# The down projection of a feed-forward layer in seven half-size products, the sample rows plain beside four of them

### What does this kernel compute?

```python
h = rmsnorm(x, norm_ffn_g)
gt, ffn_buf_new = causal_dwconv(h @ w_gate, ffn_buf, ffn_conv_w)
x = x + (jax.nn.silu(gt) * (h @ w_up)) @ w_down      # 640 x 2816 @ 2816 x 1024
```

### What does the change do?

The prompt's 512 x 2816 by 2816 x 1024 product is split in halves in all three dimensions and made of seven products p1 to p7 of 256 x 1408 by 1408 x 512. Each is worked in six units of two k-tiles (the last of one): 42 units. The sums of activation quarters are made by VectorE, the sums of weight quarters by GpSimd. A finished product stays in two PSUM banks; p6 goes on top of p1, p4 on p7 and p3 on p5, so that some banks are added to `xres` more than once. The 128 sample rows are multiplied plainly, as a third row tile of p1, p2, p5 and p3. Weights come in 512 KB pieces through six slots; p7 and p5 load two pieces for each unit.

```diff
+        SLAB = 4096
+        ROOM_A, ROOM_B = R5 + 3328, at_cb + 2 * 2688
+        dn_raw_at = [R2 + SLAB * n for n in (0, 1, 2, 4, 5, 10)]
+        dn_hi_at = [R2 + SLAB * n for n in (6, 7, 8, 9)] + [ROOM_A]
+        dn_lo_at = [R2 + SLAB * 3, ROOM_B - SLAB, R2 + SLAB * 11, ROOM_A + SLAB, ROOM_A + 2 * SLAB]
+        dn_raw = [at(f"dn_raw{n}", [P, 2, 512], o) for n, o in enumerate(dn_raw_at)]
+        dn_hi = [at(f"dn_hi{n}", [P, 2, 512], o, F32R) for n, o in enumerate(dn_hi_at)]
+        dn_lo = [at(f"dn_lo{n}", [P, 2, 512], o, F32R) for n, o in enumerate(dn_lo_at)]
...
+        LEFT = 2 * 384 * 4
+        left_at = [R0 + 2 * LEFT * n for n in range(2)] + [R1 + 2 * LEFT * n for n in range(6)] + [EARLY + 2 * LEFT * n for n in range(2)]
+        left_hi = [at(f"left_hi{n}", [P, 2, 384], o, F32R) for n, o in enumerate(left_at)]
+        left_lo = [at(f"left_lo{n}", [P, 2, 384], o + LEFT, F32R) for n, o in enumerate(left_at)]
+        left_raw = [at(f"left_raw{n}", [P, 2, 384], o + LEFT) for n, o in enumerate(left_at)]
...
+        DN_K = FT // 2
+        DN_STEPS = (DN_K + 1) // 2
+        DN_ORDER = ("p1", "p7", "p6", "p2", "p5", "p4", "p3")
+        DN_UNITS = [(p, u) for p in DN_ORDER for u in range(DN_STEPS)]
+        DN_N = len(DN_UNITS)
+        DN_QUARTERS = {"p1": ((0, 0),), "p7": ((1, 1), (0, 1)), "p6": ((0, 0),), "p2": ((1, 0),), "p5": ((0, 1), (0, 0)),
+                       "p4": ((1, 0),), "p3": ((1, 1),)}
+        DN_LOADS = [(n, q) for n, (p, _) in enumerate(DN_UNITS) for q in range(len(DN_QUARTERS[p]))]
+        DN_SAMPLES = {"p1": 0, "p2": 1, "p5": 0, "p3": 1}
+        DN_SUMS = [n for p in ("p7", "p6", "p5", "p4") for n, (q, _) in enumerate(DN_UNITS) if q == p]
+        DN_ADDS = {"p1": ((0, 0),), "p7": ((1, 1),), "p6": ((0, 1), (1, 0), (1, 1)), "p2": ((0, 0),), "p5": ((1, 1),),
+                   "p4": ((1, 0),), "p3": ((0, 1),)}
+        DN_SAMPLE_ADDS = {"p1": 1, "p2": 0, "p3": 1}
...
+        def dn_slot(n, q):
+            return dn_raw[dn_load(n, q) % len(dn_raw)][:, 0:dn_k(DN_UNITS[n][1]), :]
...
+        def dn_source(n):
+            p, u = DN_UNITS[n]
+            return dn_sum[u][:, 0:dn_k(u), :] if p in ("p7", "p6", "p4") else dn_slot(n, 0)
...
+        def dn_weights(t, n):
+            return t[n % len(t)][:, 0:dn_k(DN_UNITS[n][1]), :]
+        def left_slot(t, n):
+            return t[n if n < 2 else 2 + (n - 2) % (len(t) - 2)][:, 0:dn_k(DN_UNITS[n][1]), :]
+        def left_free(eng, n):
+            if n >= 2 + len(left_at) - 2:
+                passed(eng, ("dn", n - len(left_at) + 2))
+            elif n >= 2:
+                filled(eng, UP_LAST)
...
+        def left_source(n):
+            p, u = DN_UNITS[n]
+            if p == "p7":
+                return left_slot(left_raw, n)[:, :, 0:256]
+            return act_part(*{"p1": (0, 0), "p6": (0, 0), "p2": (0, 1), "p5": (1, 0), "p4": (1, 1), "p3": (0, 1)}[p], u)
...
-            def ready_a(h, k):
-                pe.wait_ge(s["alo_ready"], FT * h + k + 1)
-            def left_a(h, k):
-                return act_slots(FT * h + k)
-            down("dn", 0, B_DN[0], left_a, NT, ready_a)
-            down("dn", 1, B_DN[1], left_a, NT, ready_a)
...
+            DN_BANKS = {"p1": (x0, x1, s0), "p7": (z0, z1), "p6": (x0, x1), "p2": (y0, y1, s0), "p5": (x0, x1, s1),
+                        "p4": (z0, z1), "p3": (x0, x1, s1)}
...
+            def dn_product(p):
+                fresh = p in ("p1", "p7", "p2", "p5")
+                banks = DN_BANKS[p]
+                for t, b in enumerate(banks):
+                    if p != "p3" or t < 2:
+                        hold(("dn", p, t), b)
+                    else:
+                        use["dn", p, t] = use["dn", "p5", t]
+                mine = [n for n, (q, _) in enumerate(DN_UNITS) if q == p]
+                groups = [[n] for n in mine] if p != "p3" else [[n] for n in mine[:-2]] + [mine[-2:]]
+                for group in groups:
+                    for n in group:
+                        pe.wait_ge(s["dn_lo_ready"], n + 1)
+                        pe.wait_ge(s["left_lo_ready"], n + 1)
+                    for t, b in enumerate(banks):
+                        tt = slice(t * P, (t + 1) * P)
+                        begins = fresh and not (p == "p2" and t == 2)
+                        for n in group:
+                            hi, lo = left_slot(left_hi, n), left_slot(left_lo, n)
+                            wh, wl = dn_weights(dn_hi, n), dn_weights(dn_lo, n)
+                            for kk in range(dn_k(DN_UNITS[n][1])):
+                                opens = begins and n == mine[0] and kk == 0
+                                T.matmul(bank[b][:, :], hi[:, kk, tt], wh[:, kk, :], start=opens, stop=False, skip_group_check=True)
+                                T.matmul(bank[b][:, :], hi[:, kk, tt], wl[:, kk, :], start=False, stop=False, skip_group_check=True)
+                                ins = T.matmul(bank[b][:, :], lo[:, kk, tt], wh[:, kk, :], start=False, stop=True, skip_group_check=True)
+                        ended = group[-1] == mine[-1] and not (p == "p5" and t == 2)
+                        if ended:
+                            done(ins, ("dn", p, t))
+                    for n in group:
+                        if ended:
+                            ends["dn", n] = ("bank", ("dn", p, len(banks) - 1))
+                    if not ended:
+                        step(ins, ("dn", group[0]))
+            for p in DN_ORDER:
+                dn_product(p)
...
+            for at_load, (n, q) in enumerate(DN_LOADS):
+                ring_n = len(dn_raw)
+                if at_load < ring_n:
+                    passed(sp, gu_block(*(("up", FT // 2 - 2), ("up", FT // 2 - 2), ("gate", FT // 2 - 1), ("up", FT // 2 - 1),
+                                          ("up", FT // 2 - 1), ("up", FT // 2 - 1))[at_load]))
+                else:
+                    m, mq = DN_LOADS[at_load - ring_n]
+                    if m in DN_SUMS and not (DN_UNITS[m][0] == "p5" and mq == 0):
+                        sp.wait_ge(s["dn_sums"], DN_SUMS.index(m) + 1)
+                    else:
+                        sp.wait_ge(s["dn_lo_ready"], m + 1)
+                p, u = DN_UNITS[n]
+                r, c = DN_QUARTERS[p][q]
+                k = DN_K * r + 2 * u
+                D(dn_slot(n, q), A["w_down"][k * P:(k + dn_k(u)) * P, 512 * c:512 * c + 512].rearrange("(k p) c -> p k c", p=P))\
+                    .then_inc(s[f"dn_loaded{at_load % ring_n}"], 16)
+                if at_load == 8:
+                    passed(sp, ("dn", 1))
                     sp.wait_ge(s["rows_kept"], 16)
                     D(xres[:, :, :], kept).then_inc(s["rows_back"], 16)
...
+            def dn_sums(n):
+                p, u = DN_UNITS[n]
+                total = dn_sum[u][:, 0:dn_k(u), :]
+                for q in range(len(DN_QUARTERS[p])):
+                    dn_loaded(pool, n, q)
+                if p == "p7":
+                    ins = G.tensor_tensor(total, dn_slot(n, 0), dn_slot(n, 1), ALU.subtract)
+                elif p == "p6":
+                    pool.wait_ge(s["dn_lo_ready"], DN_UNITS.index(("p7", u)) + 1)
+                    ins = G.tensor_tensor(total, total, dn_slot(n, 0), ALU.add)
+                elif p == "p5":
+                    ins = G.tensor_tensor(dn_slot(n, 0), dn_slot(n, 0), dn_slot(n, 1), ALU.subtract)
+                else:
+                    pool.wait_ge(s["dn_lo_ready"], DN_UNITS.index(("p6", u)) + 1)
+                    ins = G.tensor_tensor(total, dn_slot(n, 0), total, ALU.subtract)
+                ins.then_inc(s["dn_sums"], 1)
+            evacuated(pool, UP_LAST)
+            for n in DN_SUMS:
+                dn_sums(n)
...
+            def dn_weights_hi(n):
+                dn_source_ready(e, n)
+                if n >= len(dn_hi):
+                    passed(e, ("dn", n - len(dn_hi)))
                 else:
-                    passed(e, gu_block("gate", SEVEN["gate"][-1]))
-                evacuated(e, (("up", k // 2), k % 2, 0))
-                evacuated(e, (("up", k // 2), k % 2, 1))
-                V(act_slots(n)[0], act[:, k, :], ACT.Copy).then_inc(s["ahi_ready"], 1)
+                    passed(e, gu_block(*(("gate", FT // 2 - 1) if n < 2 else ("up", FT // 2 - 1))))
+                if n == 4:
+                    evacuated(e, UP_LAST)
+                V(dn_weights(dn_hi, n), dn_source(n), ACT.Copy).then_inc(s["dn_hi_ready"], 1)
+            def left_parts_hi(n):
+                p, u = DN_UNITS[n]
+                left_free(e, n)
+                if p == "p1":
+                    for k in range(2 * u, 2 * u + dn_k(u)):
+                        for h in range(2):
+                            evacuated(e, (("up", k // 2), k % 2, h))
+                elif p == "p7":
+                    e.wait_ge(s["left_sums"], u + 1)
+                elif p == "p6":
+                    e.wait_ge(s["left_sums2"], u + 1)
+                elif p == "p3":
```

(189 more changed lines are left out.)

### What did one profiled run look like?

The page is one execution under the profiler, slowest core; times in us unless marked ns, Lnnn a source line. Parts: engine busy times, 40 slices in busy tenths (PEclk is TensorE's granted clock), DMA queues, the critical chain, the costliest instruction groups (busy, mean ns, idle before and its releaser), DMA issues.

```text
span 963.7 us, 16627 instructions
## 1 busy us (share of the span) xinstructions
PE 950.2 (99%) x6807; PEld 857.7 (89%) x6807; DVE 647.5 (67%) x1083; ACT 441.5 (46%) x807; POOL 166.9 (17%) x195
## 2 busy tenths in 40 slices
PE   8999999999999999999999999999999999999998
PEld 7899888999998877879878999999999999888887
DVE  7627788777756454672555899999999999435321
ACT  6623454548443334564564264444444446323310
POOL 0231101103562332000000232222222220000000
PEclk9999999999999999999999999999999999999999
DMA  8724152121103136243750522222222223513121
GB/s 298 236 69 142 50 171 88 45 91 50 44 3 97 37 133 199 104 153 109 251 187 2 196 91 86 88 88 89 88 88 89 88 88 105 188 28 126 58 106 54
DMA packets 73819, 103.69 MB, mean 108 GB/s; under 512 B 2576, under 2 KB 53904, under 8 KB 73360
## 3 DMA queue, kind: packets, MB, share of 16 engines
q1 hardware_dynamic: 73744, 102.63, 32.2%
HBM read 92.27 MB, written 10.35 MB: 106 GB/s over the span
## 4 chain that ended last, share of the span: by engine, by line
PE 92%; DVE 3%; ACT 2%; issue 1%; DMA 1%; POOL 0%; SPq 0%; ACTq 0%; DVEq 0%
PE bank L1176 8%; PE bank L1178 8%; PE bank L1177 8%; PE bank L519 7%; PE bank L521 7%; PE bank L520 7%; PE bank L492 6%; PE bank L460 6%; PE bank L494 5%; PE bank L493 5%; PE bank L813 2%; PE bank L545 2%; PE bank L547 2%; PE bank L546 2%; PE bank L574 1%
## 5 line engine op out<-in xcount | busy, mean ns | idle before, releaser
L2102 DVE TENSOR_TENSOR wlo<-wraw,whi 128x2048 fp32r<-128x2048 f32 (+1 forms) x56 | 126.1, 2251 | 103.3 <-ACT whi L1560 94.6
L1560 ACT ACTIVATE whi<-wraw 128x2048 fp32r<-128x2048 f32 (+1 forms) x58 | 109.3, 1885 | 98.8 <-PE bank L521 72.8
L492 PE MATMUL bank<-hhi,whi 128*128 128x320 f32 x352 | 114.3, 325 | 0.0
L494 PE MATMUL bank<-hhi,wlo 128*128 128x320 f32 x352 | 109.4, 311 | 0.0
L493 PE MATMUL bank<-hlo,whi 128*128 128x320 f32 x352 | 109.3, 311 | 0.0
L492 PEld LDWEIGHTS bank<-hhi,whi 128*128 128x128 f32 x352 | 66.8, 190 | 9.9 <-issue 9.4
L493 PEld LDWEIGHTS bank<-hlo,whi 128*128 128x128 f32 x352 | 66.8, 190 | 1.2 <-issue 1.2
L494 PEld LDWEIGHTS bank<-hhi,wlo 128*128 128x128 f32 x352 | 66.7, 189 | 0.0
L519 PE MATMUL bank<-whi,hhi 128*128 128x512 f32 x150 | 58.4, 389 | 0.0
L520 PE MATMUL bank<-wlo,hhi 128*128 128x512 f32 x150 | 58.4, 389 | 0.0
L521 PE MATMUL bank<-whi,hlo 128*128 128x512 f32 x150 | 58.3, 389 | 0.0
(11 more groups left out here) (483 smaller groups left out, 2663.7 us busy)
## 6 DMA issues: line engine op xcount, KB each, us to landing
wraw<-in_w_in SPq DMA_DIRECT2D x13, 1024.0 KB, 5.7
wraw<-in_w_gate SPq DMA_DIRECT2D x11, 1024.0 KB, 5.3
wraw<-in_w_up SPq DMA_DIRECT2D x11, 1024.0 KB, 5.3
wraw<-in_w_down SPq DMA_DIRECT2D x10, 1024.0 KB, 5.1
kTs<-in_cache_sb_k SPq DMA_DIRECT2D x8, 512.0 KB, 4.5
vraw<-in_cache_sb_v SPq DMA_DIRECT2D x8, 512.0 KB, 5.0
wraw<-in_w_mix_out SPq DMA_DIRECT2D x4, 1024.0 KB, 6.0
kmT<-in_cache_mem_k SPq DMA_DIRECT2D x8, 512.0 KB, 6.2
```

Of the source, the lines that this page charges most:

```text
L492: T.matmul(o, wh[:, k, cs], hhi[:, k, hs], start=(k == 0), stop=False)
L494: ins = T.matmul(o, wl[:, k, cs], hhi[:, k, hs], start=False, stop=(k == KD - 1))
L1560: V(wv(whi, i), wv(wraw, i), ACT.Copy).then_inc(s["w_hi_ready"], 1)
L2102: V.tensor_tensor(wv(wlo, i), wv(wraw, i), wv(whi, i).bitcast(F32), ALU.subtract)\
```

### How long did it take before?

| | |
|---|---|
| time, three executions | 963.49, 965.02, 965.22 us (median 965.02) |
| span of the profiled execution | 963.7 us |
| busy: PE / DVE / ACT / POOL (GpSimd) | 950.2 / 647.5 / 441.5 / 166.9 us |
| granted TensorE clock, mean | 0.998 of full speed |
| PE's share of the chain that ended last | 92% |

### What happened to the run time?

The kernel now needs 1.7% more time.

| | time, median us | ratio to before, 95% interval |
|---|---|---|
| before, same comparison | 964.4 | |
| after | 981.0 | 1.0172 [1.0159, 1.0185] |

The change makes the kernel 16.6 us slower. The profiled execution took 980.03 us and has a span of 978.3 us.

The account below looks back on a forecast made before the run. TensorE was taken to bound the down projection, busy through all 149.80 us. 965.0 less 15.0 for 66 matmuls plus 7 of waiting gave 957.0 us, with 951.5 to 963.5 holding it 8 times in 10.

Parts of the forecast that it names:

- 66 matmuls fewer are worth 15.0 us: Down projection: 594 matmuls against 660, each 0.227 us, all on TensorE's path, so 15.0 us saved.
- the tail: After the down projection's matmuls: the 3.3 us that follow TensorE's work were to stay as they were.
- VectorE needs 4.0 us for a unit of p7: In p7: low parts, one sum for this unit and two for p6 cost VectorE 4.0 us; TensorE's unit takes 2.7.
- the term of 7 us of waiting: From p7 to p6's start: TensorE waits about 7 us for VectorE, added to the forecast; little waiting after.
- The read-back of the residual rows delays p7's second unit: The rows' 9.8 us read queues between that unit's two pieces; its sum is ready near 833 us, as p1 ends.
- p6 starts near 855 us after about 7 us of waiting: Start of p6: near 855 instead of 848 us, from VectorE's 4.0 us per p7 unit and 2 us of bank adds.
- The way to slower: GpSimd and VectorE slow side by side, p7, p6, p4 each wait 6 us or more, clock falls; near 969 us; slower 0.07.

### Why was the prediction wrong?

The main cause: GpSimd's sums of weight quarters and VectorE's two-operand work lock each other out. With GpSimd kept busy for as long, but only writing, the changed kernel takes 958.8 us in place of 981.0. That is 22.3 us, more than the 15.0 us that the seven products save.

**66 matmuls fewer are worth 15.0 us: held.** Matmuls at the full clock still start 0.227 us apart, and the tail is 3.2 us where it was 3.3.

**VectorE needs 4.0 us for a unit of p7: this step failed.** The price was put together from operations timed one by one in the profile of before (1.23 us for 1,024 elements, 0.69 for 512) and GpSimd's 1.44 us for 512, and each engine was taken to keep its rate beside the other. It doesn't. Beside GpSimd's fills the unit took 3.7 us; beside real sums, 12.6 us for p7's second unit, 8.0 for the third. In the predicted sum it is the term of 7 us of waiting, in whose place 31.6 us came (981.0 over 964.4 less 15.0). An operation of 0.69 us took up to 2.89 us, as it stood still until GpSimd's sum of 2.7 us was through. VectorE's rates had been read in the down projection of before, where GpSimd was idle. Beside each other the two stood in the up projection, and these are its timelines, GpSimd's and then VectorE's:

```profile
737.00 1.30 POOL L1528 TENSOR_TENSOR traw_up<-wraw 128x512 f32<-128x512 f32 x1 [19.32 <-PE bank L1178]
738.26 1.30 POOL L1529 TENSOR_TENSOR wraw<-wraw 128x512 f32<-128x512 f32 x1
```

```profile
737.14 0.49 DVE L2662 TENSOR_TENSOR bank<-u,bank 128x320 f32<-128x320 f32 x1
737.67 0.49 DVE L2659 TENSOR_TENSOR act<-act,bank 128x320 f32<-128x320 f32 x1
738.07 0.49 DVE L2662 TENSOR_TENSOR bank<-u,bank 128x320 f32<-128x320 f32 x1
```

GpSimd's sums ran there beside VectorE operations that each had one operand in a PSUM bank, and neither lost anything. But the same profile also shows the lock-out, and the prediction passed over it:

```profile
563.75 2.55 POOL L1529 TENSOR_TENSOR wraw<-wraw 128x512 f32<-128x512 f32 x1
...
588.87 2.75 POOL L1528 TENSOR_TENSOR traw_up<-wraw 128x512 f32<-128x512 f32 x1 [17.56 <-PE bank L1178]
```

```profile
562.76 9.90 DVE L2635 TENSOR_TENSOR slo<-sraw,shi 128x1280 fp32r<-128x1280 f32 x4
...
574.79 1.75 DVE L2654 TENSOR_TENSOR tlo_up<-traw_up,thi_up 128x1536 fp32r<-128x1536 f32 x1
...
588.70 1.76 DVE L2654 TENSOR_TENSOR tlo_gate<-traw_gate,thi_gate 128x1536 fp32r<-128x1536 f32 x1
```

With both operands in SBUF, VectorE's subtractions of 1,280 elements took 2.5 us each beside sums, when the longer one of 1,536 took 1.75 with GpSimd idle; the sums beside them took 2.4 to 2.6 us in place of 1.30. The 1.44 us itself is a mean of nine sums of 1.30 and the one of 2.75, which began beside such a subtraction. In the changed down projection all of VectorE's cuts and sums have both operands in SBUF. The Trainium skill states the rule, in "SBUF — State Buffer", section "Who interferes with whom": a VectorE instruction with two SBUF inputs contends with a GpSimd instruction that reads SBUF, but not with one that only writes it, and one with at most one SBUF input, outside the two-port modes, stays clear. The traces agree in all three: 0.69 us becomes up to 2.89 beside reading sums, it stays 0.69 beside fills, and the bank adds stay at 0.68 us beside sums (from 923.1 us three of them went through while a sum ran).

**The read-back of the residual rows delays p7's second unit: held, and small.** GpSimd's sum for it was foreseen at 833 us and was ready at 836.3. With ScalarE filling the rows' tile in place of the read the changed kernel gains 2.5 us.

**p6 starts near 855 us after about 7 us of waiting: true only without the lock-out.** With fills in place of GpSimd's sums p6 starts at 856.1 us; in the changed kernel it starts at 875.5. Counted from p1's first matmul, that is 45.4 against 63.3 us: 17.9 of the 22.3 us lie there.

**A loss that the prediction did not see** is the first unit of p1. Its weight loads stand behind the store of the convolution's last rows, which waits for the convolution to be through, and the first load leaves at 803.4 us. With the store behind three loads the first leaves at 784.6 us and the changed kernel gains 3.9 us, and 1.8 us, not clear of the scatter, where GpSimd only writes.

**The way to slower was named but underpriced.** GpSimd and VectorE below their rates side by side, with TensorE's clock falling in the gaps, was given 969 us and a small chance. It put waits of 6 us or more in each of p7, p6 and p4; of the 22.8 us of waits before matmuls in the trace, 17.3 stand in p7 and at the head of p6, and p4 has 1.7. The clock did fall. The table by stretch of the changed kernel (length, then PE, PE loads, VectorE, ScalarE, GpSimd, then the granted clock):

```profile
845.60:854.10 8.50, 0.41 (x2) 0.00 (x0) 8.47 (x6) 1.58 (x2) 7.27 (x4) 0.81 0.99 339
854.10:857.90 3.80, 3.77 (x9) 3.01 (x10) 3.77 (x3) 0.00 (x0) 2.11 (x1) 0.53 0.48 156
```

After 8 us of idling nine matmuls ran at about half speed, the lower level of 1.2 GHz, 0.43 us apart. Nineteen matmuls of the stage went so, which at 0.2 us each is about 4 us and part of the 22.3.

The account, from the runs: 964.4 - 15.0 (66 matmuls of 0.227 us) + 22.3 (real sums against fills) + 1.8 (the store's place) + 7.5 (what remains with both taken away, 957.0 us, over 949.4) = 981.0. Of that remainder the trace shows 4.8 us as waits for VectorE in p7 and at the head of p6; a unit of p7 costs VectorE 3.7 us against TensorE's 2.7. The rest isn't located, so that the 7.5 come so near the predicted 7 is in part luck.

With GpSimd's sums made by VectorE instead, 1.22 us each, the kernel takes 967.4 us: doing GpSimd's part as well costs VectorE less than being shut out by it.

### What carries over to other kernels?

A rate read from a trace holds for the company in which it was measured: before work is put on GpSimd, look at what VectorE does at that time, and at whether its operands lie in SBUF or in PSUM. Where both engines would read SBUF, count a VectorE operation beside a GpSimd operation at up to about the length of the latter; short ones lose most, so place GpSimd's sums beside VectorE's PSUM work, or give them to VectorE. A saving of matmuls is worth only what the suppliers let through: price each stage by the slowest engine in it, and let no store that waits for something stand in the queue ahead of the loads that open the next stage.

### What did the runs show of the hardware?

- In these traces the lock goes over from engine to engine by whole instructions, so the smallest pay most. Beside back-to-back sums of GpSimd, VectorE's subtraction of 128x128 elements took 2.49 us in place of 0.28, and one of 128x512 took 2.87 in place of 0.68.
- It works both ways: in p2, where VectorE had operations with two SBUF operands back to back, they kept their 0.68 and 1.22 us, and a sum that takes GpSimd 2.7 us needed 8.1. It ended 2.35 us after VectorE, at 897.7 us, turned to six bank adds, each with one operand in PSUM; the next sum took 2.4. What decides which engine waits isn't shown.

```profile
891.89 10.51 POOL L1698 TENSOR_TENSOR dn_raw<-dn_raw,dn_raw 128x1024 f32<-128x1024 f32 x2 [19.07 <-DMA dn_raw<-in_w_down]
```

```profile
897.68 3.67 DVE L2824 TENSOR_TENSOR xres<-xres,bank 128x512 f32<-128x512 f32 x6
```

- Busy time hides it: VectorE's waiting for the lock is counted as busy (142.2 us in the stage after, 106.5 with write-only sums and the same VectorE instructions). A mean length that grew from one kernel to the other, at the same shape, is the sign to look for.
